# Latent attention outputs made transposed, with inverse row sums spread by identity products

**Trace summary.** How to read it: one execution, slowest core, us unless ns; L and a number is a source line. 1 busy time by engine, 2 the same in 40 slices (tenths; PEclk the granted TensorE clock), 3 DMA queues, 4 the chain that set the end, 5 groups by cost and what they waited for, 6 DMA issues and landing times.

```text
span 875.2 us, 13563 instructions
## 1 busy us (share of the span) xinstructions
PE 831.3 (95%) x4714; PEld 470.6 (54%) x4714; DVE 315.4 (36%) x853; ACT 264.4 (30%) x618; POOL 58.7 (7%) x65
## 2 busy tenths in 40 slices
PE   5999999989999999998999989999999999999997
PEld 3444764655555555554444468556555555555543
DVE  1554851742222222223222558228222222222232
ACT  2213642422232232233310246223222322222230
POOL 0333000000000000000042210010000000000000
PEclk9999999989999999999999989999899999999999
DMA  9651000979999999999144400039799999999941
GB/s 337 224 187 54 13 1 0 405 306 423 420 422 422 423 422 422 421 422 397 68 171 178 144 13 1 1 121 423 305 421 420 421 423 421 422 421 422 417 158 48
DMA packets 47730, 243.81 MB, mean 279 GB/s; under 512 B 4048, under 2 KB 6736, under 8 KB 22864
## 3 DMA queue, kind: packets, MB, share of 16 engines
q1 hardware_dynamic: 46848, 242.35, 68.4%
q10 hardware_dynamic: 848, 1.03, 0.3%
HBM read 242.31 MB, written 1.05 MB: 278 GB/s over the span
## 4 chain that ended last, share of the span: by engine, by line
PE 80%; DVE 8%; DMA 6%; issue 2%; ACT 2%; POOL 1%; SPq 0%; DVEq 0%; ACTq 0%; POOLq 0%
PE PS L1808 23%; PE PS L1550 13%; PE PS L1840 12%; PE PS L1852 7%; PE PS L1883 6%; PE PS L1717 6%; PE PS L1517 6%; DMA ring<-in_w_up 5%; PE PS L1775 2%; PE PS L1558 1%; PE PS L1565 1%; PE PS L1649 1%; DVE mx L1186 1%; ACT aT L771 1%; DMA h<-in_x 1%
## 5 line engine op out<-in xcount | busy, mean ns | idle before, releaser
L1808 PE MATMUL PS<-ring,aT 128*64 128x256 f32 x1984 | 229.7, 385 | 0.6 <-DMA ring<-in_w_up 0.6
L1808 PEld LDWEIGHTS PS<-ring,aT 128*64 128x64 f32 x1984 | 144.5, 139 | 101.5 <-issue 40.6
L1840 PE MATMUL PS<-ring,ocat 128*64 128x512 f32 x512 | 123.5, 604 | 0.0
L1550 PE MATMUL PS<-ring,aT 128*128 128x512 f32 (+1 forms) x256 | 110.2, 587 | 6.4 <-ACT aT L771 4.0
L1433 DVE TENSOR_TENSOR ocat<-ocat,PS 128x128 f32<-128x128 f32 x64 | 18.4, 288 | 211.0 <-ACT ocat L936 207.6
L1550 PEld LDWEIGHTS PS<-ring,aT 128*128 128x128 f32 x256 | 48.9, 195 | 64.9 <-issue 64.9
L932 ACT ACTIVATE ocat<-PS 128x256 f32<-128x256 f32 x64 | 24.5, 384 | 176.7 <-PE PS L1808 176.7
L1852 PE MATMUL PS<-pdt,tok 64*128 64x512 f32 x496 | 74.7, 419 | 1.1 <-DVE tok L1458 1.1
L926 ACT ACTIVATE pdt<-PS,aT 128x512 fp32r<-128x512 f32 x62 | 42.7, 688 | 104.6 <-PE PS L1840 104.6
L1852 PEld LDWEIGHTS PS<-pdt,tok 64*128 64x128 f32 x496 | 42.0, 184 | 31.5 <-issue 23.1
L1883 PE MATMUL PS<-ring,aT 128*128 128x512 f32 x128 | 55.9, 593 | 1.7 <-DVE aT L1063 1.7
(11 more groups left out here) (260 smaller groups left out, 797.0 us busy)
## 6 DMA issues: line engine op xcount, KB each, us to landing
ring<-in_w_gate SPq DMA_DIRECT2D x64, 1024.0 KB, 14.1
ring<-in_w_up SPq DMA_DIRECT2D x64, 1024.0 KB, 16.1
ring<-in_w_down SPq DMA_DIRECT2D x64, 1024.0 KB, 16.2
ring<-in_w_in SPq DMA_DIRECT2D x6, 2048.0 KB, 13.5
ring<-in_w_out SPq DMA_DIRECT2D x4, 2048.0 KB, 9.3
ring<-in_w_ple_gate SPq DMA_DIRECT2D x4, 2048.0 KB, 19.7
ring<-in_w_in SPq DMA_DIRECT2D x2, 1664.0 KB, 14.4
w_proj<-in_w_ple_proj SPq DMA_DIRECT2D x2, 1024.0 KB, 11.6
```

What stands on the lines that cost most here:

```text
L1550: ins = mm(PS[:, b, 0:n], aT[:, k, t * P:(t + 1) * P], w[:, k, :], start=(k == 0), stop=(k == KD - 1))
L1808: ins = mm(PS[half * BLK:(half + 1) * BLK, GU_BANK, 0:FF], xb, w[half][:, k, :], start=(k == 0), stop=(k == KD - 1))
L1840: ins = mm(PS[half * BLK:(half + 1) * BLK, bank_, :], hT[:, r % 2, k, :], w[:, k, half * CB:(half + 1) * CB], start=(k == 0), stop=(k == K ...
```

**Starting point.**

| what | value |
|---|---|
| median of 3 runs | 870.72 us (869.6 to 877.15) |
| the profiled execution's own time | 877.01 us |
| its span | 875.2 us |
| TensorE (PE) busy | 831.3 us, 95% |
| VectorE (DVE) busy | 315.4 us, 36% |
| ScalarE (ACT) busy | 264.4 us, 30% |
| GpSimd (POOL) busy | 58.7 us, 7% |
| chain that ended last | PE 80%, DVE 8%, DMA 6%, issue 2%, ACT 2%, POOL 1% |

**Computes.**

```python
# 8 latent heads, value width 64; SEQ = 256, blocks of 64 see themselves and what is before
s = jnp.where(k_chunk[None, :] <= q_chunk[:, None], s, -1e30)
o_mla = jax.nn.softmax(s, axis=-1) @ v                      # 8 x 64 = 512 columns
# 4 differential heads, two maps each, value width 128
o = o[:, :, 0] - lam * o[:, :, 1]
o_diff = rms_norm(o, subln) * (1.0 - lambda_init)           # 4 x 128 = 512 columns
h = h + jnp.concatenate([o_mla, o_diff], axis=-1) @ w_out[i]
```

**Change tried.** The latent products change sides: the values are the stationary operand and the turned probabilities move, so that the two heads of a pair come out transposed, in the two halves of the partitions. The inverse row sums of the pair, one per token, are broadcast as stationary operand and multiplied by the identity, so that they lie along the columns of the same bank; VectorE copies them to SBUF and multiplies, straight into `aT`. The differential half is normalised two maps earlier and turned by itself, four blocks per tile: the first tile before the last latent pair, the second after it. ScalarE copies both out with a gain per partition, which is now the same in the chunks 4 to 7. `w_out` is laid out with its rows in order (`(k p) n`), and the projection goes through the chunks as 4, 5, 6, 7, 0, 1, 2, 3. The spare matmul ahead of the turns goes.

```diff
+DT_BANK = (1, 5)
+OUT_K = (4, 5, 6, 7, 0, 1, 2, 3)
...
# by_partition
-        for hd in range(DH):
-            gain[64 + 16 * hd:80 + 16 * hd, l, 1] = diff_subln[l].reshape(DV // KD, KD)
+        gain[:, l, 1, KD // 2:] = diff_subln[l][:, None]
...
# SyncE
-                    src = w[layer].rearrange("(p k) n -> p k n", k=KD)[:, :, c * CB:(c + 1) * CB]
+                    w = w_out[layer].rearrange("(k p) n -> p k n", p=P) if kind[:3] == "out" else \
+                        w_ple_gate[layer].rearrange("(p k) n -> p k n", k=KD)
+                    src = w[:, :, c * CB:(c + 1) * CB]
...
# ScalarE
-                    if m >= 2:
+                    if m > MAPS:
+                        act.wait_ge(*s_OT.at(l, (m - MAPS) // 2))
+                    elif m >= 2:
                         act.wait_ge(*s_O.at(l, m))
                     act.activation(prT[:, 1, :], PS[:, T_BANK[1], 0:384], ACT.Copy).then_inc(s_Ts.sem, 1)
...
-                    if m == MAPS + 2:
+                    if m == MAPS:
                         act.wait_ge(*s_od.at(l))
                         act.activation(junk.rearrange("p (t n) -> p t n", t=TT), ocat[:, :, 512:1024],
                                        ACT.Square).then_inc(s_junk.sem, 1)
                 for t in range(TT):
-                    evac(l, 1, t)
+                    act.wait_ge(*s_dT.at(l, t + 1))
+                    act.activation(aT[:, 4:8, t * P:(t + 1) * P], bank(DT_BANK[t]).rearrange("p (k t) -> p k t", k=4),
+                                   ACT.Copy, scale=g_in[:, l, 1, 4:5]).then_inc(s_dTc.sem, 1)
...
# VectorE
+                def output_pair(m):
+                    c = (m - MAPS) // 2
+                    dve.wait_ge(*s_OT.at(l, c + 1))
+                    scale = rtmp[:, 0:SEQ]
+                    link(cp(scale, PS[:, O_BANK[0], SEQ:2 * SEQ]))
+                    tt(aT[:, c, :], PS[:, O_BANK[0], 0:SEQ], scale, ALU.mult).then_inc(s_OTe.sem, 1)
+
+                def latent_inverse(m):
+                    dve.wait_ge(*s_exp.at(l, m + 2))
+                    nc.vector.reciprocal(rinv[:, m:m + 2, :], sums[:, m:m + 2, :]).then_inc(s_inv.sem, 1)
...
-                        src = bank(b).rearrange("p (t n) -> p t n", t=TT)[:, :, 0:MV]
-                        tt(ocat[:, :, MV * hd:MV * (hd + 1)], src, rinv[:, m, :].unsqueeze(2).broadcast_to([P, TT, MV]),
-                           ALU.mult).then_inc(s_Oe.sem, 1)
...
                     cp(prT[:, 0, :], PS[:, T_BANK[0], 0:384]).then_inc(s_Tv.sem, 1)
+                    if m >= MAPS:
+                        latent_inverse(m)
                     if m + 4 < 16:
                         maximum(m + 4)
                         maximum(m + 5)
+                    if m == MAPS + 2:
+                        sub_norm()
                     if m == MAPS + 4:
-                        sub_norm()
-                    if m == MAPS + 6:
                         sub_scale()
-                    output(m)
-                    output(m + 1)
-                dve.wait_ge(*s_Oe.at(l))
-                dve.sem_inc(s_oc.sem, 1)
-                for t in range(TT):
-                    evac(l, 1, t)
+                    if m < MAPS:
+                        output(m)
+                        output(m + 1)
+                    else:
+                        output_pair(m)
...
# TensorE
+                def latent_values(m):
+                    pe.wait_ge(*s_Tv.at(l, m // 2 + 1))
+                    pe.wait_ge(*s_Ts.at(l, m // 2 + 1))
+                    if m == MAPS:
+                        pe.wait_ge(*s_Oe.at(l))
+                    else:
+                        pe.wait_ge(*s_OTe.at(l, (m - MAPS) // 2))
+                    for t in range(TT):
+                        for j in range(2):
+                            hd = m + j - MAPS
+                            mm(PS[j * MV:(j + 1) * MV, O_BANK[0], t * P:SEQ], vm[:, t, hd * MV:(hd + 1) * MV],
+                               prT[:, j, 2 * t * P:(2 + t) * P], start=(t == 0), stop=(t == TT - 1))
+                    pe.wait_ge(*s_inv.at(l, (m - MAPS) // 2 + 1))
+                    for t in range(TT):
+                        for j in range(2):
+                            ins = mm(PS[j * MV:(j + 1) * MV, O_BANK[0], SEQ + t * P:SEQ + (t + 1) * P],
+                                     rinv[:, m + j, t:t + 1].broadcast_to([P, MV]), ident, start=True, stop=True)
+                    ins.then_inc(s_OT.sem, 1)
+
+                def turn_diff(t):
+                    pe.wait_ge(*s_oc.at(l))
+                    for k in range(4):
+                        ins = tr(PS[:, DT_BANK[t], k * P:(k + 1) * P], ocat[:, t, 512 + k * P:512 + (k + 1) * P])
+                    ins.then_inc(s_dT.sem, 1)
...
-                    values(m)
-                    values(m + 1)
-
-                spare(7, 1, SEQ)
-                turn_tile(l, 1, ocat, 0)
-                turn_tile(l, 1, ocat, 1)
+                    if m < MAPS:
+                        values(m)
+                        values(m + 1)
+                    else:
+                        if m == 14:
+                            turn_diff(0)
+                        latent_values(m)
+                turn_diff(1)
...
-                    for k in range(KD):
-                        ins = mm(bank(4 + 2 * t + c), aT[:, k, t * P:(t + 1) * P], w[:, k, :], start=(k == 0),
-                                 stop=(k == KD - 1))
+                    for k in OUT_K:
+                        if t == 0 and c == 0 and k == 3:
+                            pe.wait_ge(*s_OTe.at(l))
+                        ins = mm(bank(4 + 2 * t + c), aT[:, k, t * P:(t + 1) * P], w[:, k, :], start=(k == OUT_K[0]),
+                                 stop=(k == OUT_K[-1]))
...
-                aT_ready(l, 1, 0)
+                pe.wait_ge(*s_dTc.at(l, 1))
+                pe.wait_ge(*s_OTe.at(l, 3))
                 out_part(0, 0)
+                pe.wait_ge(*s_dTc.at(l, 2))
                 out_part(0, 1)
-                aT_ready(l, 1, 1)
```

More of the change, by code:

```diff
@@ L209 @@
 GU_BANK, H_BANK, Y_BANK, LAST_BANK = 4, 5, 6, 7
+NTH = {0: 0, 2: 1, 3: 2}
+OUT_K = (4, 5, 6, 7, 0, 1, 2, 3)
 class Stage:
@@ L412, in trunk_kernel @@
         s_hn1 = stage("hn1", 1)
-        s_tr = stage("tr", 4 * 4)
-        s_aTv = stage("aTv", 4 * 2)
-        s_aTs = stage("aTs", 4 * 2)
+        s_tr = stage("tr", 3 * 4)
+        s_aTv = stage("aTv", 3 * 2)
+        s_aTs = stage("aTs", 3 * 2)
         s_z = stage("z", 4)
@@ L449, in trunk_kernel @@
         s_Ts = stage("Ts", 8)
-        s_O = stage("O", 16)
-        s_Oe = stage("Oe", 16)
+        s_O = stage("O", MAPS)
+        s_Oe = stage("Oe", MAPS)
+        s_OT = stage("O_transposed", MH // 2)
+        s_OTe = stage("O_transposed_scaled", MH // 2)
+        s_inv = stage("latent_sums_inverted", MH // 2)
+        s_dT = stage("diff_turned", TT)
+        s_dTc = stage("diff_turned_copied", TT)
         s_od = stage("od", 1)
@@ L567, in load @@
                     c = int(kind[-1])
-                    w = w_out if kind[:3] == "out" else w_ple_gate
-                    src = w[layer].rearrange("(p k) n -> p k n", k=KD)[:, :, c * CB:(c + 1) * CB]
+                    w = w_out[layer].rearrange("(k p) n -> p k n", p=P) if kind[:3] == "out" else \
+                        w_ple_gate[layer].rearrange("(p k) n -> p k n", k=KD)
+                    src = w[:, :, c * CB:(c + 1) * CB]
                     dst = slots(item, KD, CB)
@@ L767, in evac @@
             def evac(l, n_, t):
-                act.wait_ge(*s_tr.at(l, 4 * n_ + 2 * t + 2))
+                act.wait_ge(*s_tr.at(l, 4 * NTH[n_] + 2 * t + 2))
                 for k in range(4, 8):
@@ L1032, in gains @@
                 dve.wait_ge(loaded["small"], 48)
-                nc.vector.memset(g_in[0:64, :, 1, :], 1.0)
                 for l in range(DEPTH):
                     init = 0.8 - 0.6 * math.exp(-0.3 * l)
-                    ts(g_in[64:P, l, 1, :], g_in[64:P, l, 1, :], 1.0 - init, None, ALU.mult)
+                    ts(g_in[:, l, 1, KD // 2:], g_in[:, l, 1, KD // 2:], 1.0 - init, None, ALU.mult)
                     tt(g_k[0:NOPE, l:l + 1], g_nope[0:NOPE, l, 0:1], g_nope[0:NOPE, l, 1:2], ALU.mult)
@@ L1059, in evac @@
             def evac(l, n_, t):
-                dve.wait_ge(*s_tr.at(l, 4 * n_ + 2 * t + 1))
+                dve.wait_ge(*s_tr.at(l, 4 * NTH[n_] + 2 * t + 1))
                 g = g_in[:, l, n_, 0:4].unsqueeze(2).broadcast_to([P, 4, P])
@@ L1192, in output @@
                     b = O_BANK[m % 2]
[L1193 to L1198, removed]
-                        else:
[L1200 to L1210, removed]
-                        src = bank(b).rearrange("p (t n) -> p t n", t=TT)[:, :, 0:MV]
-                        tt(ocat[:, :, MV * hd:MV * (hd + 1)], src, rinv[:, m, :].unsqueeze(2).broadcast_to([P, TT, MV]),
-                           ALU.mult).then_inc(s_Oe.sem, 1)
+                    src = bank(b).rearrange("p (t n) -> p t n", t=TT)[:, :, 0:DV]
```

(32 more changed lines are left out.)

**Effect.** The edit saved 0.62% of the run time.

The changed kernel takes 867.12 us (median of 10, 865.41 to 872.0); the kernel before, timed beside it, has a median of 875.84 us (869.6 to 877.25). The ratio is 0.9938 with a 95% interval of 0.9913 to 0.9963, about 5.4 us of 872. Timed again, the ratio was 0.9938 once more (0.991 to 0.9965). The kernel before spreads over three groups of times, near 870, 873.5 and 877 us, and six of its ten executions here lie in the upper two, so the two medians stand further apart, 8.7 us, than the ratio says.

The account below looks back on a forecast made before the run. VectorE was taken to set the pace in the eight latent maps. Tail 3.1 less 0.6 left and 0.6 added gives about 1.9 us per layer, about 3.7 in two: 867.2 us, range 864.0 to 870.8.

Parts of the forecast that it names:

- the clock: TensorE's clock at the output projection, counted only as a loss: about 3.3 us per layer if it falls after a wait.
- the tail and its rest: Between last latent product and output projection: about 3.1 us per layer, of which one four-block turn, about 0.6 us, remains.
- all that follows moves along: After the output projection: everything, the weight stream too, hangs on it, so two layers give about 3.7 us.
- what the latent maps lose: In the latent maps: VectorE's copy of spread sums costs 0.1 to 0.2 us a pair, some 0.6 us in all.
- that move: Differential half's norm (1.65 us on GpSimd) and 1.22 us scaling go two maps earlier, staying on VectorE's path.
- the rival: Near map 12 the early norm makes TensorE wait some 2.5 us, its clock falls: 874 us; no separate chance given.
- the products with the identity: In the latent pairs: products added on TensorE to spread the inverse sums, named without a separate price.

**Why the prediction held in its range, and where its steps missed.**

The forecast took about 3.7 us off, some 1.9 us of path per layer. Measured was a ratio of 0.9938, about 5.4 us, so the direction and the range held and the size was short. That 867.12 us lies beside the 867.2 of the forecast is in good part luck. The forecast subtracted from a median of 870.72 us, and over more executions the kernel before sits higher; 867.2 is 3.5 below that median, not 3.7; the path gave less than forecast, 1.57 us per layer; and the clock, which the forecast did not count as a gain, gave more.

**The main cause.** The wait in series between the last latent product and the output projection was taken apart: 3.12 us before, 0.59 after. Net of what the stretch ahead lost, the projection starts 1.57 us sooner after the first latent map in the second layer and 1.56 in the first, 3.1 us in all. Two idle products, 1.72 us together, put ahead of each of the two projections, brought the time back to about that of the kernel before at equal clock (869.63 and 869.93 us).

**Right: the tail and its rest.** The forecast took a gap of 3.1 us and 0.6 us left of it for one turn of four blocks; the trace has 3.12 and 0.59.

**Right: all that follows moves along.** From the second projection to the end it is 321.6 us before and 321.3 after, with a fallen clock in the second layer's dispatch in both profiles. In another profile of the unchanged kernel, without that fall, it is 318.4.

**The step that failed: what the latent maps lose.** The forecast said 0.6 us per layer, for the copy of the spread sums in every pair. Measured is 0.96, and for another reason. The first interval between VectorE's copies of the turned latent probabilities, which has a pair's copy and multiply but no norm before or after, grew by 0.05 us, so no run shows 0.1 to 0.2 us a pair; the way from the last copy to the end of the last product shrank by 0.25. The growth is 1.15 us in one interval, the one into which the norm of the differential half moved with its sum of squares. The interval that the norm left kept its length (2.98 and 2.99 us), as the scaling took its place there. The forecast had called that move neutral, as it stays on VectorE's path either way. It isn't: before, its 1.22 us scaling ran while TensorE made the last products; now that scaling, with GpSimd's 1.65 us ahead of it, holds up the copy for them. With the late norm and the transposed outputs kept, the last product ended 0.53 us sooner, but the projection started 0.45 us later, since the turn and ScalarE's copy then stood in the tail. So the early norm accounts for 0.53 of the 0.96 us. The other 0.43 comes with the transposed outputs themselves. Without the early norm TensorE waited 1.35 us for ScalarE's copy ahead of one pair, whose products now start only when both of its copies are there; that this wait makes the 0.43 is argued, not shown.

**Which part carries it.** From the copy of the first latent map's probabilities to the projection, first layer: 14.25 us before, 13.14 with the transposed latent outputs alone, 14.13 with the early differential half alone, 12.69 with both. The early half is worth 0.1 us by itself and 0.45 on top of the other. With it alone the kernel took 874.91 us, no faster than before (ratio 1.0017, 0.9991 to 1.0043), with a mean clock of 0.991 or less in 11 of 12 executions. With the transposed outputs alone it took 870.24 us (ratio 0.9962, 0.9945 to 0.9979).

**Half missed: the clock.** It stood in the forecast only as a way to lose: some 2.5 us of waiting ahead of the third of the four latent pairs, then a projection that loses 3.3 us per layer to a fallen clock, 874 us. The wait came, at 1.65 us in either layer, and the clock held at 1.00 through latent maps and projection in the changed kernel's profile. With the early half alone the rival came true in one layer of two: after a wait of 1.84 us in each, the clock stayed full in the first layer, and in the second it fell to 0.50 and the projection came 2.2 us late. What the forecast did not have is that the change also meets fewer falls of the clock to 0.50 elsewhere: no execution of 22 had a mean clock of 0.991 or less, against 35 of 70 before, where 0.988 means about 877 us and 0.995 about 870. At 0.995 to 0.996 the change is worth 3.7 us (870.48 and 866.80); the rest of the 5.4 goes with the clock. Why the falls come less often is open. The ten lowest of the 22 lie at 0.992 to 0.994. With the transposed outputs alone none of 12 executions was at 0.991 or less either. That the kernel with idle products ahead of both projections, its old times restored, met the falls again in 5 of 12 speaks for when the stages start, not for what the change computes, but idle products in the first layer alone left it undecided (3 of 12). Of the 3.7 us, 3.1 are the two layers' path and 0.6 are not placed by the traces. These may lie ahead of the path: the first layer's head turns, with no edited instruction of the engines before them, began at 82.05 to 83.77 us in the eight profiles. That 3.7 is also the forecast's sum is chance.

**What the products cost.** The forecast named the products with the identity and gave them no price, and a pair did not get dearer on TensorE. Before, the 12 passes of the first latent pair took 1.55 us, from 539.92 to 541.47 (chain that ended last, start us, us, what):

```profile
539.92 0.43 PE PS L1681 x2
540.35 0.22 PE PS L1682 x2
...
541.25 0.22 PE PS L1683 x2
541.47 0.66 PE PS L1517 x6
```

After, 16 passes take 1.31 us, 0.87 for the products and 0.44 for spreading the sums. This is the 0.25 us by which the way from the last copy to the end of the last product shrank. The eight passes that spread the sums have 64 stationary columns each; eight turns of 128 columns took 0.89 us, twice as long. That fits two heads of a pair running side by side, but a weight load of 64 columns is also shorter than one of 128 (139 and 193 ns on average in two groups of the profile after), and no run here separates the two. The Trainium skill, "TensorEngine Tiling (Array Packing)", section "When to Use Tiling", names this very swap of the stationary and the moving operand, together with two-fold column tiling, where the moving side is 64 wide. The trace agrees with it in direction: the products of a pair went from 1.55 to 0.87 us.

**What to carry to other kernels.**

A stage that ends in "scale, turn, copy" is worth rebuilding so that its last product already comes out in the layout of the next one; most of the path that was won here came from that (1.1 of 1.56 us per layer). Moving side work earlier is not free because it is on the same engine either way: look at what it ran beside, and at which copy now waits for it. Where a kernel's times fall into groups, list the granted clock of every execution and compare at equal clocks before giving microseconds to a change.

**What the runs showed of the hardware.**

The clock falls on the same kernel at some executions and not at others, after the same gaps. At the second layer's attention start TensorE waited 0.41, 0.59 and 1.00 us in the first profile of the kernel before and 0.41, 0.59 and 1.01 in its second; in the first the clock fell to 0.50 (1.2 GHz) for some 6.8 us, in the second it stayed at 1.00 (2.4 GHz), as it did after the same waits in the changed kernel. The Trainium skill, "TensorE: Matmul & The Clock Gate", section "What's actually happening", says that the watch on the engine's activity runs free and does not begin anew with a kernel; that would let the same gaps end either way, as these two traces have it, though no run here shows the watch itself.
